# Cached attention of a hybrid decoder step: value products of a sequence in eight parts instead of one run

## The chip, the cores and the metric

One core of one Trainium2 chip. The time is that of one execution of the whole kernel on the device, in microseconds (us); the kernel before took 3152.28 us, the median of 3 runs.

## What is computed

One inference step of a trunk with two layers: latent attention (MLA), a gated convolution FFN, an S5 state-space layer, a second FFN. The change lies in the attention of the decode batch: 8 sequences of 4 new tokens each, over 4096 cached positions in 32 pages of 128 rows. A page holds compressed latents of 256 numbers and a shared rotary key of 32.

```python
def mla_keys_values(ckv, kpe, w_kv_up, g_kn):
    kv = (ckv @ w_kv_up).reshape(ckv.shape[:-1] + (N_HEADS, QK_NOPE + V_HEAD))
    k_nope, v = kv[..., :QK_NOPE], kv[..., QK_NOPE:]
    k_pe = jnp.broadcast_to(kpe[..., None, :].astype(k_nope.dtype), k_nope.shape[:-1] + (QK_ROPE,))
    k = rmsnorm(jnp.concatenate([k_nope, k_pe], axis=-1), g_kn)
    return k, v
...
    def one_sequence(a):
        pt, q1, c1, r1 = a
        c_all = jnp.concatenate([ckv_pool[pt].reshape(past, KV_LORA).astype(c1.dtype), c1], axis=0)
        r_all = jnp.concatenate([kpe_pool[pt].reshape(past, QK_ROPE).astype(r1.dtype), r1], axis=0)
        k, v = mla_keys_values(c_all, r_all, *kv_w)
        return causal_attend(q1, k, v, q_pos, k_pos)
```

The kernel never forms the values: it takes the probabilities times the latents (32 columns of 8 heads by 4 tokens, by 256 numbers and a column of ones for the mass) and applies the value weights to the means at the end.

## The kernel before

`attend_cache` streams pages. `sequences` (L1153) runs a step for each sequence: steps 0 and 1 unrolled, 2 to 5 in a loop of two turns, 6 to 9 unrolled; steps 8 and 9 have no pages and only finish. Every engine runs the same order of pages, written out by hand in `stream` (L1163): `page(b, p)` for p = 0 to 31, and behind certain pages a piece of work on the sequence before, from a table `at`. Semaphores alone tie the engines together. Nothing is planned by a program.

For each page:
- SP (L1198) loads the latents into a ring of 16 pages and the rotary keys beside them, once TensorE (`page_done`) and POOL (`stored`, `kpe_sqd`) are through with the old contents.
- TensorE (`page`, L1288) first transposes the next page (two transposes, L1270), then waits for `cl_done` of this page and for `sq_done` and `s_kept` of the page two back, and makes 12 products of high and low halves (L1304 with 256 columns, L1306 with 288): the keys' nope parts and the scores. Behind pages with p % 4 = 1 comes the transpose of the next four rotary keys (L1280), behind those with p % 4 = 3 their scores (L1285).
- ScalarE copies the high half of the transposed page (`hi`, L1390), squares the keys of the page two back (L1397), and once in four pages copies rope scores, turns keys and takes a root (L1424).
- VectorE makes the low half (`lo`, L1502), adds up the scores (L1511) and the squares (L1512) of the page two back, and once in four pages scales a group (L1533, L1539, L1543, L1545).
- POOL squares the rotary keys (L1238) and copies the page from the ring into `cache` (L1239), which holds two sequences. Before page 0 of step b it waits for `pv_done` b - 1, since the half that it writes is read until then.

Behind pages 1 to 15 of step b, the softmax of sequence b - 1 is finished: last group (`begin`, L1547), top over a column and over a row, shift, and the exponentials on ScalarE behind page 15 (L1435). `probs` then holds the probabilities. Behind page 31, TensorE runs `values(b)` (L1327): 32 products of 32 columns of `probs` by the 257 columns of a cached page, page pg into strip pg % 4 of the bank `misc` (rows of 32), then one product for the 4 new tokens (L1336), which gives `pv_done`. In the next step, VectorE copies the bank (`keep_part`, L1588), and the mass (L1344), the mean and its transposition (L1351) follow behind pages 1 to 6. Other work in `misc` stands behind pages 3, 5, 8 and 11 (`sum_mass`, `turn_mean`, `turn_top`, `spread_top`).

Step 8 has no pages: there the pieces for sequence 7 follow each other directly, and `values(8)` after them.

Of the kernel before, what the change touches and what calls it, by code (L numbers as in the profile page):

```python
# [37 lines left out]
TS = NSEQ * NDEC  # L38
# [5 lines left out]
H, QL, KVL, NOPE, ROPE, VH = 8, 384, 256, 64, 32, 64  # L44
# [4 lines left out]
NPAGE = PAST // PAGE  # L49
# [19 lines left out]
def in_range(i, lag, n):  # L69

    return not isinstance(i, int) or 0 <= i - lag < n
# [478 lines left out]

LD, AR, AI, DT, MAG, TH, N1, R, HALF, SN, SH, LR1, DEN, CR, CI, X1, X2, CO = range(18)
MUL, ADD, SUB = ALU.mult, ALU.add, ALU.subtract
# [46 lines left out]
class Preparation:  # L599
# [59 lines left out]
    def functions(self, act):  # L659
# [3 lines left out]
        nc.scalar.activation(v[:, SN, :], v[:, R, :], ACT.Sin).then_inc(self.funcs_done, 1)  # L663
        nc.scalar.activation(v[:, SH, :], v[:, HALF, :], ACT.Sin).then_inc(self.funcs_done, 1)

# [24 lines left out]
    def arguments(self, pool):  # L690
# [12 lines left out]
        ts(c(R), c(R), 3.1415925, ALU.min, -3.1415925, ALU.max)  # L703
        self.nc.gpsimd.tensor_scalar(c(HALF), c(R), 0.5, None, MUL).then_inc(self.args_done, 1)

# [323 lines left out]
def attend_cache(nc, io, consts, keep, o_new):  # L1029
# [9 lines left out]
    qT_s, kT_s, c_new = keep["qT_s"], keep["kT_s"], keep["c_new"]  # L1039
    QC = H * NDEC  # L1040
# [2 lines left out]
    NG = NPAGE // GP  # L1043
    RG = 4
    NS = P // QC
    HALF = H * NOPE // 2
    with ExitStack() as ctx:
        def sb(name, shape, dt=F32):
            return ctx.enter_context(nc.sbuf_tensor("ca_" + name, shape, dt))

        def ps(name, shape):
            return ctx.enter_context(nc.psum_tensor("ca_" + name, shape, F32))

        def sem(name):
            return ctx.enter_context(nc.semaphore("ca_" + name))
# [3 lines left out]

        wa_hi = sb("wa_hi", [P, KK, HALF], F32R)  # L1060
        wa_lo = sb("wa_lo", [P, KK, HALF], F32R)
        wb_hi = sb("wb_hi", [P, 2, KK, HALF + QC], F32R)
        wb_lo = sb("wb_lo", [P, 2, KK, HALF + QC], F32R)
# [3 lines left out]
        probs = shared[:, 0:(NPAGE + 1) * QC].rearrange("p (n c) -> p n c", c=QC)  # L1067
# [25 lines left out]
        part = sb("part", [P, KVL + 1])  # L1093
# [7 lines left out]
        misc = ps("misc", [P, 512])  # L1101
# [21 lines left out]
        stored = sem("stored")  # L1123
# [16 lines left out]
        p_done = sem("p_done")  # L1140
        pv_done = sem("pv_done")
# [21 lines left out]
        def stream(b, page, at):  # L1163

            for p in range(NPAGE):
                if not isinstance(b, int) or b < NSEQ:
                    page(b, p)
                if p in at:
                    at[p](b)
# [74 lines left out]
        def _(pe):  # L1244
            pe.wait_ge(w_in, 16)

            for h in range(H):
                for k in range(KK):
                    mm = nc.tensor.transpose(kn[0:NOPE, k, h // 4, (h % 4) * P:(h % 4 + 1) * P], w_kv[:, k, h, 0:NOPE], ident[:, :])
            mm.then_inc(wk_turned, 1)  # L1250
            pe.wait_ge(wkT_kept, 2)
            for h in range(H):
                for k in range(KK):
                    mm = nc.tensor.matmul(misc[:, (k * H + h) * TS:(k * H + h + 1) * TS], wkT[:, h, k * P:(k + 1) * P],
                                          qT_s[0:NOPE, h, :], start=True, stop=True)
            mm.then_inc(qc_done, 1)
            for h in range(H):
                mm = nc.tensor.matmul(rope_bank[0:TS, h * TS:(h + 1) * TS], kT_s[:, h, :], qT_s[:, h, :], start=True, stop=True)
# [65 lines left out]
                    pe.wait_ge(diag_done, b)  # L1324
                    nc.tensor.matmul(misc[:, 0:QC], ones[0:QC, :], top_diag[:, :], start=True, stop=True).then_inc(top_spread, 1)

            def values(b):  # L1327

                if in_range(b, 1, NSEQ):
                    pe.wait_ge(p_done, b)  # L1330
                    pe.wait_ge(stored, b * NPAGE)
                    for pg in range(NPAGE):
                        strip = slice(pg % NS * QC, (pg % NS + 1) * QC)
                        mm = nc.tensor.matmul(misc[strip, 0:KVL + 1], probs[:, pg, :], cache[:, (b - 1) % 2, pg, :],
                                              start=(pg < NS), stop=(NPAGE - NS < pg), tile_position=(0, strip.start))
                    mm = nc.tensor.matmul(misc[0:QC, 0:KVL + 1], probs[0:TS, NPAGE, :], c_new[:, :], start=False, stop=True)  # L1336
                    mm.then_inc(pv_done, 1)

            def sum_mass(b):

# [15 lines left out]
            rope_scores(0, 0)  # L1356

            def step(b):
                stream(b, page, {3: sum_mass, 5: turn_mean, 8: turn_top, 11: spread_top})
                values(b)  # L1360

            sequences(pe, step)
            pe.wait_ge(mean_kept, NSEQ)
            for h in range(H):
                for k in range(KK):
                    mm = nc.tensor.matmul(kn[0:TS, 0, 0, h * VH:(h + 1) * VH], mean_cT[:, k, h, :, :].rearrange("p b t -> p (b t)"),
                                          w_kv[:, k, h, NOPE:], start=(k == 0), stop=(k == KK - 1))
# [84 lines left out]
        def _(dve):  # L1452
# [25 lines left out]
            nc.vector.tensor_tensor(gather[:, 0, :], ident[:, 0:QC], ident[:, QC:2 * QC], ALU.add)  # L1478
            for g in range(2, NS):
                dve.drain()  # L1480
                nc.vector.tensor_tensor(gather[:, 0, :], gather[:, 0, :], ident[:, g * QC:(g + 1) * QC], ALU.add)
            dve.drain()
            for g in range(1, NS):
                copied = nc.vector.tensor_copy(gather[:, g, :], gather[:, 0, :])
# [1589 lines left out]
def build(nc, io):  # L3074
# [9 lines left out]
    with ExitStack() as ctx:  # L3084
        def sb(name, shape, stack=ctx):
            return stack.enter_context(nc.sbuf_tensor(name, shape, F32))

        consts = make_constants(nc, ctx)
        resid = sb("resid", [P, KT, T])
        prep_dram = nc.dram_tensor("s5_prep", [P, PREP], F32, kind="Internal").ap()  # L3090
        with ExitStack() as mixer:
            keep = {"qT_s": sb("qT_s", [QKH, H, TS], mixer), "kT_s": sb("kT_s", [QKH, H, TS], mixer),
                    "c_new": sb("c_new", [TS, KVL + 1], mixer)}
            o_all = keep["o_all"] = sb("o_all", [P, TP // P, H * VH], mixer)
            o_new = sb("o_new", [TS, H * VH], mixer)
            with ExitStack() as prompt:
                keep["qT"] = sb("qT", [QKH, H, TP], prompt)
                keep["kT"] = sb("kT", [QKH, H, TP], prompt)
                keep["v_all"] = sb("v_all", [P, TP // P, H * VH], prompt)
                project(nc, io, resid, consts, keep)  # L3100
                attend_prompt(nc, io, consts, keep, o_all, prep_dram)
            attend_cache(nc, io, consts, keep, o_new)
            add_attention(nc, io, consts, resid, o_all, o_new)
        clear_semaphores()
        inv = sb("inv", [P, T])
        ffn(nc, io, consts, resid, inv, 0, True)
        s5_layer(nc, io, consts, resid, inv, prep_dram)
        clear_semaphores()
        ffn(nc, io, consts, resid, inv, 1, False)
        write_out(nc, io, consts, resid)  # L3110
# [50 lines left out]
```

## Time and profile before

| | |
|---|---|
| median of 3 runs (lowest to highest) | 3152.28 us (3148.0 to 3152.99) |
| time of the profiled execution | 3163.95 us |
| its span | 3162.0 us |
| granted TensorE clock over the span, share of full | 0.966 |
| cached attention, first key product to the end of its last copy | some 448 to 1001 us of the span |
| TensorE busy | 2949.9 us (93%) |
| VectorE busy | 1933.8 us (61%) |

The profile is of one execution. Engines are written PE (TensorE's products), PEld (its weight loads), DVE (VectorE), ACT (ScalarE), POOL (GpSimd), SP. Times in the rows below are us from the start of the span; L and a number is a line of the kernel before. An fp32 product is two records, a round each.

### The profile page before, as it was taken

Reading aid. Unit: us, or ns where it says so; the run is one execution under the profiler, and the core shown is the slowest. Engines: PE = TensorE matmul, PEld = TensorE weight load, DVE = VectorE, ACT = ScalarE, POOL = GpSimd, SP = SyncE. Lnnn points to the kernel's source line nnn. Section 1 sums busy time; section 2 is a strip of 40 time slices with the busy share of each in tenths; the row PEclk is TensorE's granted clock in tenths of the full one; section 3 lists DMA queues with packets and bytes.
Section 4 is the critical chain, followed back from the end, with each engine's and each line's share of the span. In section 5 each row is a group of like instructions: output and inputs, shape, how many; then the busy total and the mean of one; then the engine's idle time right before and its main releaser. Section 6 shows DMA issues by size and latency. Waiting matters only on the chain. (4 is left out here: it accounts for less than half of the span.)

```text
span 3162.0 us, 54664 instructions
## 1 busy us (share of the span) xinstructions
PE 2949.9 (93%) x19178; PEld 2759.6 (87%) x19178; DVE 1933.8 (61%) x3776; ACT 968.6 (31%) x1717; POOL 451.2 (14%) x652
## 2 busy tenths in 40 slices
PE   7978979999998899999999978987989999999998
PEld 4646669989996799999999978977988999999998
DVE  2446658777775565666666576853247665666665
ACT  3434335555553322222222232212123212222221
POOL 1004212122220000000000017640000000000000
PEclk9989989999998999999999998988989999999999
DMA  3110023222220111111111133325111111111111
GB/s 103 33 22 1 34 61 80 73 74 68 72 74 33 33 61 41 51 42 46 53 40 40 34 115 69 84 49 174 47 33 60 41 47 40 47 46 46 50 37 67
DMA packets 262505, 175.44 MB, mean 55 GB/s; under 512 B 77961, under 2 KB 247642, under 8 KB 262058
## 3 DMA queue, kind: packets, MB, share of 16 engines
q1 hardware_dynamic: 262314, 173.03, 18.9%
q8 instruction: 103, 1.69, 0.2%
q14 instruction: 88, 0.72, 0.1%
HBM read 150.54 MB, written 22.29 MB: 55 GB/s over the span
## 5 line engine op out<-in xcount | busy, mean ns | idle before, releaser
L1607 PE MATMUL f_up<-f_h_hi,f_wu_hi 128*128 128x352 f32 x2112 | 459.4, 326 | 33.5 <-DVE f_wu_lo L2066 33.5
L1607 PE MATMUL f_up<-f_h_hi,f_wu_lo 128*128 128x352 f32 x2112 | 456.9, 324 | 0.0
L1607 PE MATMUL f_up<-f_h_lo,f_wu_hi 128*128 128x352 f32 x2112 | 456.4, 324 | 0.0
L1607 PEld LDWEIGHTS f_up<-f_h_hi,f_wu_hi 128*128 128x128 f32 x2112 | 361.2, 190 | 36.3 <-DVE f_wu_lo L2066 36.3
L1607 PEld LDWEIGHTS f_up<-f_h_hi,f_wu_lo 128*128 128x128 f32 x2112 | 364.2, 189 | 0.0
L1607 PEld LDWEIGHTS f_up<-f_h_lo,f_wu_hi 128*128 128x128 f32 x2112 | 360.2, 188 | 0.0
L1985 ACT ACTIVATE f_conv<-f_u_row,f_taps 128x1056 f32<-128x1056 f32 x88 | 111.9, 1271 | 754.8 <-DVE f_u_row L2100 754.8
L2169 DVE TENSOR_TENSOR resid<-resid,f_down 128x352 f32<-128x352 f32 x528 | 271.7, 519 | 108.5 <-PE f_down L1934 105.4
L1934 PE MATMUL f_down<-f_a_hi,f_wd_hi 128*128 (+1 forms) x960 | 317.4, 331 | 6.2 <-DVE resid L2169 5.8
L1934 PE MATMUL f_down<-f_a_hi,f_wd_lo 128*128 (+1 forms) x960 | 309.6, 322 | 0.0
L1934 PE MATMUL f_down<-f_a_lo,f_wd_hi 128*128 (+1 forms) x960 | 309.4, 322 | 0.0
L2100 DVE TENSOR_TENSOR f_u_row<-f_up,inv 128x1056 f32<-128x1056 f32 x88 | 110.5, 1256 | 288.0 <-PE f_up L1607 287.5
L1866 POOL TENSOR_TENSOR f_wd_lo<-f_wd,f_wd_hi 128x1024 fp32r<-128x1024 f32 x40 | 95.7, 2392 | 1269.8 <-ACT f_wd_hi L1976 1269.8
L2130 DVE SCALAR_TENSOR_TENSOR f_conv<-f_u_row,f_taps,f_conv 128x512 f32<-128x512 f32 x176 | 203.7, 1188 | 11.7 <-issue 2.6
L1934 PEld LDWEIGHTS f_down<-f_a_hi,f_wd_hi 128*128 128x128 f32 x960 | 180.3, 188 | 22.5 <-DVE resid L2169 14.6
L2116 DVE SCALAR_TENSOR_TENSOR f_conv<-f_u_row,f_taps,f_conv 128x512 f32<-128x512 f32 x176 | 129.0, 765 | 106.4 <-ACT f_u_new L1987 106.4
L1934 PEld LDWEIGHTS f_down<-f_a_lo,f_wd_hi 128*128 128x128 f32 x960 | 181.0, 189 | 0.0
L1934 PEld LDWEIGHTS f_down<-f_a_hi,f_wd_lo 128*128 128x128 f32 x960 | 180.7, 188 | 0.0
L1304 PE MATMUL ca_kn<-ca_wa_hi,ca_cT_hi 128*128 128x256 f32 x512 | 157.7, 323 | 17.3 <-DVE ca_scores L1511 16.7
L1512 DVE TENSOR_REDUCE ca_ssum<-ca_sq 128x8 f32<-128x512 f32 x256 | 173.8, 679 | 0.0
L1502 DVE TENSOR_TENSOR ca_cT_lo<-ca_tc,ca_cT_hi 128x256 fp32r<-128x256 f32 x256 | 107.7, 421 | 90.9 <-ACT ca_cT_hi L1390 87.6
L1397 ACT ACTIVATE ca_sq<-ca_kn 128x512 f32<-128x512 f32 x256 | 152.6, 596 | 1.6 <-PE ca_kn L1306 1.6
(393 smaller groups left out, 5781.7 us busy)
## 6 DMA issues: line engine op xcount, KB each, us to landing
f_wu<-ffn_w_up SPq DMA_DIRECT2D x88, 512.0 KB, 3.9
ca_ring<-cache_ckv SPq DMA_DIRECT2D x256, 128.0 KB, 2.0
f_wd<-ffn_w_down SPq DMA_DIRECT2D x44, 512.0 KB, 4.1
sg_w<-ssm_w_out SPq DMA_DIRECT2D x16, 512.0 KB, 3.7
s_spill<-resid SPq DMA_DIRECT2D x8, 528.0 KB, 6.8
s_u<-sm_ut SPq DMA_DIRECT2D x8, 528.0 KB, 2.7
sg_y_raw<-s_y SPq DMA_DIRECT2D x8, 528.0 KB, 5.8
resid<-s_spill SPq DMA_DIRECT2D x8, 528.0 KB, 7.9
```

The costliest lines, as they stand in the source:

```text
L1304: nc.tensor.matmul(kn[:, p % 2, 0, 0:HALF], c[:, p % 2, k * P:(k + 1) * P], wa[:, k, :], start=(x == 0 and k == 0), stop=(x == 2 and k == ...
L1397: nc.scalar.activation(sq[:, p % 2, :].rearrange("p (a c) -> p a c", a=2), kn[:, p % 2, :, 0:HALF], ACT.Square).then_inc(sq_done, 1)
L1502: nc.vector.tensor_tensor(cT_lo[:, p % 2, :], tc[:, p % 2, 0:KVL], cT_hi[:, p % 2, :], ALU.subtract).then_inc(cl_done, 1)
L1512: nc.vector.tensor_reduce(ssum[:, b % 2, p, :], sq[:, p % 2, :].rearrange("p (h d) -> p h d", h=H), AXX, ALU.add).then_inc(ss_done, 1)
L1607: mm = nc.tensor.matmul(out(c), w, x(c), start=(first and n == 0), stop=(last and n == 2))
L1866: nc.gpsimd.tensor_tensor(lo[:, jj, :], wd[:, :], hi[:, jj, :], ALU.subtract).then_inc(wd_lo_done, 1)
L1934: mm = nc.tensor.matmul(down[:, x % 2, 0:CH], w[:, jj, m * P:(m + 1) * P], a[:, chunk(c)], start=(jj == 0 and q == 0), stop=(jj == GJ - 1 ...
L1985: nc.scalar.activation(conv[:, half, :], u_row[:, half, 2:], ACT.Identity, bias=taps[:, 3, bass.ds(t, 1)], scale=taps[:, 2, bass.ds(t, 1)])
L2100: nc.vector.tensor_tensor(u_row[:, half, 2:].rearrange("p (c n) -> p c n", c=NCH), up[:, half, :, 0:CH], inv[:, :].rearrange("p (c n) -> p ...
L2116: nc.vector.scalar_tensor_tensor(out=c[:, own], in0=u_row[:, half, own.start + 1:own.stop + 1], scalar=w[1], in1=c[:, own], op0=ALU.mult, ...
L2130: nc.vector.scalar_tensor_tensor(out=c[:, own], in0=u_row[:, half, own], scalar=w[0], in1=c[:, own], op0=ALU.mult, op1=ALU.add)
L2169: nc.vector.tensor_tensor(cur, cur, down[:, x % 2, 0:CH], ALU.add).then_inc(added, 1)
```

## The change

`values` gets a part number. Part 0 waits as the run did; each part makes the products of four pages, one for each strip, and the last also that of the new tokens. The parts stand behind pages 18 to 25 of the next sequence. Nothing else is altered. In step 8, which has no pages, the eight parts follow each other.

```diff
+    VPARTS = 8
...
-            def values(b):
+            def values(b, part):
 
                 if in_range(b, 1, NSEQ):
-                    pe.wait_ge(p_done, b)
-                    pe.wait_ge(stored, b * NPAGE)
-                    for pg in range(NPAGE):
+                    if part == 0:
+                        pe.wait_ge(p_done, b)
+                        pe.wait_ge(stored, b * NPAGE)
+                    each = NPAGE // VPARTS
+                    for pg in range(part * each, (part + 1) * each):
                         strip = slice(pg % NS * QC, (pg % NS + 1) * QC)
                         mm = nc.tensor.matmul(misc[strip, 0:KVL + 1], probs[:, pg, :], cache[:, (b - 1) % 2, pg, :],
                                               start=(pg < NS), stop=(NPAGE - NS < pg), tile_position=(0, strip.start))
-                    mm = nc.tensor.matmul(misc[0:QC, 0:KVL + 1], probs[0:TS, NPAGE, :], c_new[:, :], start=False, stop=True)
-                    mm.then_inc(pv_done, 1)
+                    if part == VPARTS - 1:
+                        mm = nc.tensor.matmul(misc[0:QC, 0:KVL + 1], probs[0:TS, NPAGE, :], c_new[:, :], start=False, stop=True)
+                        mm.then_inc(pv_done, 1)
...
             def step(b):
-                stream(b, page, {3: sum_mass, 5: turn_mean, 8: turn_top, 11: spread_top})
-                values(b)
+                at = {3: sum_mass, 5: turn_mean, 8: turn_top, 11: spread_top}
+                for part in range(VPARTS):
+                    at[18 + part] = lambda b, part=part: values(b, part)
+                stream(b, page, at)
```

TensorE's order behind page 31 of a looped step, before; `ca_misc` is the bank of the value products, `ca_shared` the probabilities, `ca_tc` the transposed page:

```order
L1306 MATMUL ca_kn<-ca_wb_hi,ca_cT_lo 128x288
L1284 REGISTER_ALU
L1285 ISA
L1285 MATMUL ca_rope_bank<-ca_q_diag,ca_kpeT 128x128
L1334 MATMUL ca_misc<-ca_cache,ca_shared 32x257 x32
L1336 MATMUL ca_misc<-c_new,ca_shared 32x257
L1270 MATMUL ca_tc<-ident,ca_ring 128x128 x2
```

The same place with the change (all lines are one higher here, those behind `values` four):

```order
L1307 MATMUL ca_kn<-ca_wb_hi,ca_cT_lo 128x288
L1285 REGISTER_ALU
L1286 ISA
L1286 MATMUL ca_rope_bank<-ca_q_diag,ca_kpeT 128x128
L1271 MATMUL ca_tc<-ident,ca_ring 128x128 x2
L1295 REGISTER_ALU
L1300 ISA
L1305 MATMUL ca_kn<-ca_wa_hi,ca_cT_hi 128x256
```

The run of 32 and the product behind it are gone from here, and the transposes of the next page follow the rope scores.

Behind page 25 with the change, TensorE, the last of the eight parts (behind pages 18 to 24 stands the L1337 row alone):

```order
L1307 MATMUL ca_kn<-ca_wb_hi,ca_cT_lo 128x288
L1281 MATMUL ca_rope_bank<-ident,ca_kpe 128x128
L1337 MATMUL ca_misc<-ca_cache,ca_shared 32x257 x4
L1340 MATMUL ca_misc<-c_new,ca_shared 32x257
L1271 MATMUL ca_tc<-ident,ca_ring 128x128 x2
```

Each part stands between the key products of its page and the transposes of the page after the next. The orders of the other engines are the same as before.

## Rows read from the trace of the kernel before

**Rows 1.** The page: busy us (share of the span) x instructions.
```profile
PE 2949.9 (93%) x19178; PEld 2759.6 (87%) x19178; DVE 1933.8 (61%) x3776; ACT 968.6 (31%) x1717; POOL 451.2 (14%) x652
```

**Rows 2.** Windows view: PE, PEld, DVE, ACT, POOL busy; clock, DMA share, GB/s.
```profile
571.00:977.00 406.00, 389.65 (x3289) 368.57 (x3291) 311.29 (x890) 218.85 (x551) 85.13 (x240) 1.00 0.26 68
```

**Rows 3.** Waits view, 571 to 977 us: engine, line, releaser: total us, times, longest.
```profile
POOL ca_kpe_sq L1238 <- PE ca_misc L1336: 156.8, 6, 26.8
PEld ca_kn L1304 <- DVE ca_cT_lo L1502: 19.0, 25, 1.3
PE ca_kn L1304 <- DVE ca_scores L1511: 13.3, 16, 1.1
```

**Rows 4.** Timeline of PE, a run behind page 31: start, us, engine, line, idle before.
```profile
843.02 0.38 PE L1285 MATMUL ca_rope_bank<-ca_q_diag,ca_kpeT 128*128 x2
843.34 3.67 PE L1334 MATMUL ca_misc<-ca_cache,ca_shared 128*32 128x257 f32 x64
846.94 0.62 PE L1336 MATMUL ca_misc<-c_new,ca_shared 32*32 32x257 f32 x2
847.49 0.44 PE L1270 MATMUL ca_tc<-ident,ca_ring 128*128 128x128 f32 x2
847.68 0.37 PE L1304 MATMUL ca_kn<-ca_wa_hi,ca_cT_hi 128*128 128x256 f32 x1
```

**Rows 5.** Timeline of PE, pages 22 and 23 of the same step.
```profile
826.45 0.30 PE L1306 MATMUL ca_kn<-ca_wb_hi,ca_cT_lo 128*128 128x288 f32 x1
826.58 0.38 PE L1270 MATMUL ca_tc<-ident,ca_ring 128*128 128x128 f32 x2
826.72 0.36 PE L1304 MATMUL ca_kn<-ca_wa_hi,ca_cT_hi 128*128 128x256 f32 x1
...
828.30 0.38 PE L1285 MATMUL ca_rope_bank<-ca_q_diag,ca_kpeT 128*128 x2
828.52 0.38 PE L1270 MATMUL ca_tc<-ident,ca_ring 128*128 128x128 f32 x2
828.79 0.36 PE L1304 MATMUL ca_kn<-ca_wa_hi,ca_cT_hi 128*128 128x256 f32 x1
```

**Rows 6.** Timeline around the ends of pages 18 and 19 of the same step.
```profile
816.40 1.28 ACT L1424 ACT_TABLE_LOAD   x1
...
817.63 0.38 PE L1270 MATMUL ca_tc<-ident,ca_ring 128*128 128x128 f32 x2
...
819.14 0.36 PE L1304 MATMUL ca_kn<-ca_wa_hi,ca_cT_hi 128*128 128x256 f32 x1 [1.13 <-DVE ca_scores L1511]
...
820.95 0.38 PE L1270 MATMUL ca_tc<-ident,ca_ring 128*128 128x128 f32 x2
...
821.43 0.36 PE L1304 MATMUL ca_kn<-ca_wa_hi,ca_cT_hi 128*128 128x256 f32 x1
```

**Rows 7.** Timeline of PE, from step 0 to step 1, where no run stands.
```profile
509.07 0.38 PE L1270 MATMUL ca_tc<-ident,ca_ring 128*128 128x128 f32 x2
509.68 0.36 PE L1304 MATMUL ca_kn<-ca_wa_hi,ca_cT_hi 128*128 128x256 f32 x1 [0.23 <-DVE ca_scores L1511]
```

**Rows 8.** Timeline of PE and DVE behind the last page of all.
```profile
976.50 0.30 PE L1306 MATMUL ca_kn<-ca_wb_hi,ca_cT_lo 128*128 128x288 f32 x1
976.73 3.67 PE L1334 MATMUL ca_misc<-ca_cache,ca_shared 128*32 128x257 f32 x64
...
977.57 0.68 DVE L1512 TENSOR_REDUCE ca_ssum<-ca_sq 128x8 f32<-128x512 f32 x1
980.99 0.43 DVE L1588 COPY ca_part<-ca_misc 128x257 f32<-128x257 f32 x1 [2.74 <-PE ca_misc L1336]
```

**Rows 9.** Timeline of DVE and POOL, pages 3 and 7 of step 6.
```profile
853.19 1.44 POOL L1239 COPY ca_cache<-ca_ring 128x256 f32<-128x256 f32 x4
853.74 1.02 DVE L1543 TENSOR_TENSOR ca_scores<-ca_scores,ca_rms 128x128 f32<-128x128 f32 x1
...
862.06 0.29 DVE L1543 TENSOR_TENSOR ca_scores<-ca_scores,ca_rms 128x128 f32<-128x128 f32 x1
```

## The prediction

> **What bounds the kernel now.** I read the page's busy shares first: TensorE is busy 93% of the span, VectorE 61%, ScalarE 31% [rows 1]. Then the windows view of the cached attention, the only stage the change touches. From 571 to 977 us (sequences 2 to 7) TensorE is busy 389.65 of 406 us, VectorE 311.29, at a granted clock of 1.00 [rows 2]. So this part is bound by TensorE, with VectorE close behind; in the tail after the last page, steps follow each other singly (below). The waits view gives what TensorE does not use: over these 406 us it waits 13.3 us for L1511 (the sum of scores), and its weight loads 19.0 us for L1502 (the low half of a latent page); these overlap in part [rows 3]. Work put into such a wait is free. Work put anywhere else in the paged part is paid for in full, wherever it stands. The question is therefore how many of the eight places hold a wait, and what it costs to stop the page products eight times instead of once.
>
> **What is removed: one run per sequence.** The timeline shows the run behind page 31. From the rope scores at 843.02 to the first key product of the next page at 847.68 are 4.66 us [rows 4]. The same passage without a run needs 0.22 us from rope scores to transposes (828.30 to 828.52) and 0.14 us from transposes to key product (826.58 to 826.72) [rows 5], so 0.36. The run costs 4.66 - 0.36 = **4.30 us**. It divides so:
> - entry: the first L1334 comes 0.32 us behind the rope scores, where the transposes come after 0.22: 0.10
> - 64 records, four strips at a time, so 16 rounds, in the 3.60 us from 843.34 to L1336 at 846.94: 0.225 a round, with the step to the single product in it
> - L1336, two rounds: 0.45
> - exit: L1336 and what follows it fill 0.55 us up to the transposes, so 0.10 beyond its rounds, and the key product comes 0.19 behind the transposes, not 0.14: together 0.15.
>
> **What is added: eight parts.** A part is entry 0.10, two rounds 0.45, exit 0.15: **0.70 us**. That the entry costs as much behind a key product is seen behind the last page: L1306 to L1334 is 0.23, L1306 to the transposes elsewhere 0.13 [rows 5, 8]. The last part carries L1336 as well, 0.45. Together 8 x 0.70 + 0.45 = 6.05, or 1.75 us more TensorE time per sequence than the run: seven more entries and exits of 0.25.
>
> Two rules of the Trainium skill speak against the change here. "TensorEngine Tiling (Array Packing)", Key Properties, says that a change of tiling mode drains the engine; the trace agrees, with 0.10 to go in and 0.15 to come out. "TensorE: Matmul & The Clock Gate", Single matmul latency, gives a lone matmul (398 + N) / 2.4 ns; if each switch cost all of the fixed 166 ns, a part would be an estimated 0.45 + 0.33 = 0.78, and the total below, which holds 49 such parts, 3.9 us larger. The rows show less, so the sum goes by them.
>
> **What the parts fall into.** Behind page 18 ScalarE loads a table (1.28 us, L1424) before it can pass on the next page, and the key product comes 1.51 us behind the transposes, against 0.14 [rows 6]: 1.37 us of wait, which hides the first part wholly (0.70). Behind page 19 that distance is 0.48, so 0.34 hidden (VectorE's L1511 is late). Behind page 23, as behind every page with p % 4 = 3, it is 0.27, so 0.13 hidden [rows 5]. At pages 20, 21, 22, 24 and 25 TensorE runs without a wait. Exposed: 6.05 - 0.70 - 0.34 - 0.13 = **4.88 us**.
>
> **What the run covered.** Today ScalarE and VectorE finish the last pages while it runs; without it the next sequence meets VectorE at work. The one boundary without a run, from sequence 0 to 1, shows that: 0.61 us from transposes to key product, against 0.14 [rows 7]: **0.47 us** new. Then VectorE still owes the squares of page 30 (L1512, 0.68 [rows 8]) when it enters the stretch of pages 1 to 5. Against that POOL, which waits 156.8 us in six waits for the end of the run [rows 3], no longer copies 16 pages at a stroke there; beside those copies L1543 takes 1.02 us on VectorE, elsewhere 0.29 [rows 9]. Its wait will now end behind page 25. I set lag and relief against each other and take zero. The bounds are +0.68 (all of that turns into a wait) and -0.73 (all of the longer L1543 was a wait), each six times: +4.1 and -4.4.
>
> "SBUF — State Buffer", Who interferes with whom, in the Trainium skill says that a VectorE instruction with two SBUF inputs is held up by a GpSimd instruction that reads SBUF; the pair of durations of L1543 agrees. By that rule alone the relief would be the full 0.73.
>
> **Six boundaries** (sequences 1 to 6): 4.88 - 4.30 + 0.47 = +1.05 each, **+6.3**. One of them is the loop's way back. TensorE's sequencer now reaches the branch earlier by the run's instructions, so I take the wait for the branch as it is, give or take 1 us.
>
> **The last pages.** The run of sequence 6 stands behind the last page of all, and the tail's chain waits for it: VectorE has finished the last sums by 978.25 and copies the product (L1588) at 980.99, after 2.74 us of idle time [rows 8]. That run is now in pages 18 to 25 as well: 4.88 - 2.74 = **+2.1**. Sequence 7's own products have no next sequence; its eight parts follow each other directly, as one run. SP's queue issues the same DMAs in the same order; POOL's copies come earlier, and nobody waited for them.
>
> **Sum.** 6.3 + 2.1 = +8.4. The profiled execution (3163.95 us, span 3162.0) would come to 3172.4. It lies 11.7 above the median of the three runs, 3152.28, which would come to **3160.7 us**. With x for the price of a part the sum is 49x - 25.9: each of seven sequences has seven parts that the table load doesn't hide, and 25.9 holds what is removed and hidden. It is zero at x = 0.53.
>
> **Rivals.**
> - *Hidden switches* (faster). If the strip weights go in while the last key product still streams, and the next weights while the strips do, a part costs its bare rounds, x = 0.45, and the sum is -3.8: 3148.5. With all of POOL's relief, -8.2: 3144.1. It decides at x = 0.53. For it: weight loads are busy 87% beside products at 93% [rows 1], so elsewhere they overlap. Against it: all entries and exits of the runs show the same gaps.
> - *VectorE takes over*. If every sequence enters pages 1 to 5 late and the lag goes on, +8.4 + 4.1: 3164.8. For it: the waits for L1502 and L1511 are already VectorE's. Against it: the lag at the start of a sequence is already priced once, in the 0.47.
> - *Full drains*. Each switch costs a whole passage through the array; an exit then delays the transposes and what follows. Half as much again on the 0.25 is x = 0.825: +14.5, 3166.8. Against it: the measured 0.10 and 0.15. The Trainium skill's page "TensorE: Matmul & The Clock Gate" points this way, by the estimate above.
> - *Relief, or more waits than counted*. If the contention was itself what TensorE waited for, or later parts fall into waits, +8.4 - 4.4 = +4.0 down to 0: 3152 to 3156. For it: the waits of rows 3 are up to 5.4 us a sequence, of which only 1.37 + 0.34 lie where I counted. Against it: from page 20 to 25 the timeline shows pages like those of rows 5, so the rest lies where no part stands.
>
> **Chances and range.** Forecast (+6.3 to +11) 0.41; VectorE's lag (beyond +11) 0.11; full drains 0.08; relief or more waits (-6.3 to +6.3) 0.31; hidden switches together with relief (below -6.3) 0.09. A measurement of this kernel can tell about 0.2%, 6.3 us, from no change: slower 0.60, within 0.31, faster 0.09. The range runs from 3152.5 (the lower end of the relief) to 3168 (lag or drains, and 1.2 us for the spread of the medians).
>
> **What would show it.** In the new profile: eight groups of eight L1337 records per sequence, each with an entry of 0.10 and an exit of 0.15; behind page 18 the key product still 1.5 us behind the moment the page products end; page distances from 20 to 25 longer by 0.70; the passage from page 31 to the next sequence 4.30 - 0.47 = 3.83 us shorter; POOL's wait for the products at about half; the tail's L1588 within 0.3 us of the last sums, with some 2.7 us less from the last key product to the end of the stage. I am wrong if a part costs under 0.5 us, if waits at pages 1 to 5 change by more than 1 us a sequence, or if a wait appears at pages 26 to 31, where POOL's copies now fall.

## The result and the profile after

| | before | after |
|---|---|---|
| median of 13 runs each, us | 3151.3 (3147.0 to 3160.37) | 3162.09 (3157.03 to 3176.24) |
| profiled execution, us | 3163.95 | 3159.03 |
| its span, us | 3162.0 | 3157.0 |
| attention stage in it, us | 552.5 | 560.4 |

The changed kernel takes 1.0039 times the time of before, interval 1.0026 to 1.0052: slower beyond the noise, though by far less than 2%. By the medians that is 10.8 us, by the ratio 12.3. The forecast was slower by 8.4.

The two profiled executions alone would say the opposite, 5 us faster (the prediction's 3172.4 us for the profiled execution missed by 13). So the sums below are made in the **attention stage**: from the first key product of page 0 to the end of the last copy of the new tokens' outputs (`o_new`). It takes 7.9 us longer. All that lies outside it is the same program in both kernels and came out 13 us apart, 2609.4 and 2596.6 us; from the end of the stage on, the time at half clock was 137.8 us in the one and 117.2 in the other. Over the thirteen profiles of this and the other versions that rest ran from 2591 to 2609 us.

The page as a whole tells little, since the work is the same. Against [rows 1], first line of the page, busy us (share) and instructions:

```profile
PE 2948.4 (93%) x19178; PEld 2745.2 (87%) x19178; DVE 1933.1 (61%) x3776; ACT 971.5 (31%) x1717; POOL 450.4 (14%) x652
```

The windows view of sequences 2 to 7, columns as in [rows 2], is 416.1 us long where it was 406. TensorE's idle time fell from 16.4 to 12.7 us and its busy time rose by 13.8: it is busier and later.

```profile
572.90:989.00 416.10, 403.43 (x3320) 368.18 (x3319) 312.53 (x901) 224.10 (x559) 82.41 (x230) 1.00 0.26 67
```

The waits view from 572 to 989 us answers [rows 3]. The weight loads wait 11.2 us for the low half of a page where it was 19.0, the key products 10.4 us for the scores where it was 13.3. POOL's waits for the value products are shorter, 78.4 us in five where it was 156.8 in six (95.2 with the sixth, which lies ahead of this window). No engine's wait names POOL; what its copies do to VectorE comes below.

```profile
POOL ca_kpe_sq L1239 <- PE ca_misc L1340: 78.4, 5, 16.4
...
PEld ca_kn L1305 <- DVE ca_cT_lo L1508: 11.2, 14, 1.1
...
PE ca_kn L1305 <- DVE ca_scores L1517: 10.4, 18, 1.2
```

**The parts.** TensorE's timeline of pages 18 and 19 in step 5, columns as in [rows 4], with ScalarE's table load (from ScalarE's timeline) first; the products of the pages between are left out:

```profile
822.21 1.28 ACT L1430 ACT_TABLE_LOAD   x1
...
823.30 0.29 PE L1307 MATMUL ca_kn<-ca_wb_hi,ca_cT_lo 128*128 128x288 f32 x1
823.53 0.64 PE L1337 MATMUL ca_misc<-ca_cache,ca_shared 128*32 128x257 f32 x8
824.10 0.44 PE L1271 MATMUL ca_tc<-ident,ca_ring 128*128 128x128 f32 x2
824.95 0.35 PE L1305 MATMUL ca_kn<-ca_wa_hi,ca_cT_hi 128*128 128x256 f32 x1 [0.41 <-DVE ca_scores L1517]
...
826.54 0.38 PE L1286 MATMUL ca_rope_bank<-ca_q_diag,ca_kpeT 128*128 x2
826.85 0.64 PE L1337 MATMUL ca_misc<-ca_cache,ca_shared 128*32 128x257 f32 x8
827.42 0.44 PE L1271 MATMUL ca_tc<-ident,ca_ring 128*128 128x128 f32 x2
827.62 0.37 PE L1305 MATMUL ca_kn<-ca_wa_hi,ca_cT_hi 128*128 128x256 f32 x1
```

Behind page 18 the key product used to wait 1.13 us [rows 6]; it now waits 0.41, and the page takes 3.10 us before and after: the first part is free. Behind page 19 the part stands between rope scores (826.54) and key product (827.62), 1.08 us where [rows 5] have 0.49 at page 23; of it 0.31 is the way in, 0.57 the part, 0.20 from transposes to key product. A passage without a part has 0.22 and 0.14. So a part is 0.57 + 0.09 + 0.06 = **0.72 us**. Behind page 25, same view:

```profile
841.77 0.27 PE L1281 MATMUL ca_rope_bank<-ident,ca_kpe 128*128 128x128 f32 x1
841.97 0.64 PE L1337 MATMUL ca_misc<-ca_cache,ca_shared 128*32 128x257 f32 x8
842.54 0.62 PE L1340 MATMUL ca_misc<-c_new,ca_shared 32*32 32x257 f32 x2
843.09 0.44 PE L1271 MATMUL ca_tc<-ident,ca_ring 128*128 128x128 f32 x2
843.28 0.37 PE L1305 MATMUL ca_kn<-ca_wa_hi,ca_cT_hi 128*128 128x256 f32 x1
```

The boundary from step 5 to 6, where [rows 4] have the run, 4.66 us from rope scores to key product. Now it is 0.86, with VectorE named as the one waited for:

```profile
853.85 0.38 PE L1286 MATMUL ca_rope_bank<-ca_q_diag,ca_kpeT 128*128 x2
854.07 0.38 PE L1271 MATMUL ca_tc<-ident,ca_ring 128*128 128x128 f32 x2
854.71 0.36 PE L1305 MATMUL ca_kn<-ca_wa_hi,ca_cT_hi 128*128 128x256 f32 x1 [0.26 <-DVE ca_scores L1517]
```

**Every page at once.** The distance between the first key products of a page and of the next, read from TensorE's timeline, adds up to the whole step. Mean over the regular steps 2, 5 and 6 (1 has no run in front of it; 3 and 4 lie at the loop's turn), us, good to 0.01; pages not named differ by under 0.05:

| page | 1 | 3 | 19 | 20 | 21 | 22 | 23 | 24 | 25 | 27 | 31 | step |
|---|---|---|---|---|---|---|---|---|---|---|---|---|
| before | 2.23 | 2.37 | 2.24 | 1.72 | 1.84 | 1.72 | 2.07 | 1.73 | 1.83 | 2.07 | 6.25 | 67.03 |
| after | 1.89 | 2.12 | 2.66 | 2.44 | 2.56 | 2.44 | 2.67 | 2.44 | 3.10 | 1.99 | 2.45 | 67.74 |

Pages 19 to 25 give +5.16, page 31 -3.80, pages 1, 3 and 27 -0.67: together +0.7, the difference of the steps. The whole stage: step 0 +0.5 (no part stands there; its first page varies from 2.60 to 3.15 us over the profiles), step 1 +1.38, 2 +1.22, 3 +1.08, 4 +1.39, 5 +0.31, 6 +0.61, sequence 7 +4.47 up to its last key product and -3.05 behind it. Sum +7.9.

The tail in VectorE's timeline: where the copy of the product waited 2.74 us [rows 8], it now follows the last sums at once.

```profile
989.66 0.68 DVE L1518 TENSOR_REDUCE ca_ssum<-ca_sq 128x8 f32<-128x512 f32 x1
990.26 0.42 DVE L1594 COPY ca_part<-ca_misc 128x257 f32<-128x257 f32 x1
```

### The profile page after: what moved, and what is told of

Same layout as the page of the kernel before. It is cut to its first block and busy times, and to the rows that moved or that the text cites. A ratio compares the mean times of both kernels' runs of the same rounds, so it can differ in the third digit from the quotient of the medians.

```text
span 3157.0 us, 54664 instructions
## 1 busy us (share of the span) xinstructions
PE 2948.4 (93%) x19178; PEld 2745.2 (87%) x19178; DVE 1933.1 (61%) x3776; ACT 971.5 (31%) x1717; POOL 450.4 (14%) x652
## 5 line engine op out<-in xcount | busy, mean ns | idle before, releaser
L1940 PEld LDWEIGHTS f_down<-f_a_hi,f_wd_hi 128*128 128x128 f32 x960 | 180.8, 188 | 22.4 <-DVE resid L2175 14.5
```

The costliest lines, as they stand in the source:

```text
L1940: mm = nc.tensor.matmul(down[:, x % 2, 0:CH], w[:, jj, m * P:(m + 1) * P], a[:, chunk(c)], start=(jj == 0 and q == 0), stop=(jj == GJ - 1 ...
```

## The experiments

Theories. **S**: a stop of the page products costs 0.25 us whatever stands in it, so the time goes by the number of stops, less the waits that they happen to fill. **V**: what costs is the pause at the end of a sequence that VectorE and ScalarE lose; then any version without a run behind page 31 is as slow. In all kernels below the products keep their order; only the places differ, by a table of (page, first group, last group), a group being four pages. The edit to the kernel before, with one table per experiment:

```diff
+    VALUES = ((25, 0, 8),)
...
-            def values(b):
+            def values(b, first, last):
...
-                    pe.wait_ge(p_done, b)
-                    pe.wait_ge(stored, b * NPAGE)
-                    for pg in range(NPAGE):
+                    if first == 0:
+                        pe.wait_ge(p_done, b)
+                        pe.wait_ge(stored, b * NPAGE)
+                    for pg in range(first * NS, last * NS):
...
-                    mm = nc.tensor.matmul(misc[0:QC, 0:KVL + 1], probs[0:TS, NPAGE, :], c_new[:, :], start=False, stop=True)
-                    mm.then_inc(pv_done, 1)
+                    if last * NS == NPAGE:
+                        mm = nc.tensor.matmul(misc[0:QC, 0:KVL + 1], probs[0:TS, NPAGE, :], c_new[:, :], start=False, stop=True)
+                        mm.then_inc(pv_done, 1)
...
-                stream(b, page, {3: sum_mass, 5: turn_mean, 8: turn_top, 11: spread_top})
-                values(b)
+                at = {3: sum_mass, 5: turn_mean, 8: turn_top, 11: spread_top}
+                for p, first, last in VALUES:
+                    at[p] = lambda b, first=first, last=last: values(b, first, last)
+                stream(b, page, at)
```

Results, us. Step is the mean of steps 2, 5 and 6; it leaves out the loop's turn and the tail, where the granted clock differs from execution to execution (below). Each ratio, with its 95% interval, is to runs of the kernel before taken in the same series; their medians were 3151.3 to 3152.2. No version differs by 2%, so what follows rests on the intervals and on the steps.

| version | median (runs) | ratio to before | stage | step |
|---|---|---|---|---|
| before | 3151.3 (13) | | 552.5 | 67.03 |
| the change | 3162.09 (13) | 1.0039 [1.0026, 1.0052] | 560.4 | 67.74 |
| the change again | 3164.07 (5) | 1.0039 [1.0026, 1.0052] | 562.9 | 67.74 |
| one run, page 25 | 3155.88 (11) | 1.0012 [1.0003, 1.0021] | 553.6 | 66.74 |
| one run, page 18 | 3140.88 (6) | 0.9963 [0.9948, 0.9977] | 543.2 | 65.29 |
| the same again | 3145.33 (12) | 0.9978 [0.9965, 0.9991] | 543.9 | 65.31 |
| two, 18 and 19 | 3147.04 (12) | 0.9988 [0.9976, 1.0001] | 550.3 | 65.74 |
| four, 18 to 21 | 3153.77 (11) | 1.0006 [0.9996, 1.0016] | 553.5 | 66.28 |
| eight, 24 to 31 | 3161.5 (10) | 1.0029 [1.0018, 1.004] | 564.1 | 68.62 |
| one run, page 15 | 3147.61 (10) | 0.9986 [0.9968, 1.0003] | 546.1 | 65.83 |
| halves, 15 and 18 | 3140.62 (6) | 0.9956 [0.9941, 0.9972] | 540.7 | 64.57 |
| the same again | 3140.51 (5) | 0.9954 [0.9941, 0.9967] | 540.6 | 64.56 |
| page 18, new tokens at 31 | 3143.03 (7) | 0.9968 [0.9954, 0.9982] | 542.8 | 65.26 |

### One run behind page 25

`VALUES = ((25, 0, 8),)`

> All 32 products and L1336 as one run behind page 25, none behind page 31. Theory S (the change costs its seven more mode switches of 0.25 us a sequence, less what waits hide): the run costs its 4.3 us as before, the passage from page 31 is 3.8 us shorter, POOL's relief gives some 0.6 back, the last sequence pays 4.3 and saves 2.7: within 3 us of the kernel before, so some 10 us below the eight parts. Rival V (what costs is that VectorE and ScalarE lose the pause at the end of a sequence): as slow as the eight parts, +8 us or more.

Measured: ratio 1.0012, a step of 66.74, 0.29 less than before. Page 25 takes 6.13 us, its old 1.83 and exactly the run's 4.30, page 31 2.46. **V falls** as the main cause: this version has no pause at the end of a sequence either. What the missing pause costs is the 0.5 us of wait in page 31 (2.46 for the 1.95 of before without the run), and shorter pages 1 and 3 give 0.60 back. The run is worth the same wherever no wait lies. The change differs from this version only in the number of stops and in the waits that its parts at pages 18, 19 and 23 fill, and is 1.00 us a step slower. S had said within 3 us of before and some 10 below the eight parts: the stage is 1.1 above before and 6.8 below the change, the median 4.0 above and 6.2 below, so the gain over the eight parts was forecast too large.

### One run behind page 18, twice

`VALUES = ((18, 0, 8),)`

> The whole run behind page 18. S: as behind page 25, but 1.37 us there, 0.34 behind page 19 and 0.13 behind page 23 are waits that the run fills: 1.8 us less in each of 7 sequences, so -10 to -13 us against the kernel before. If only the length of a part counts and waits can't be filled: as the run behind page 25. V: +8 us.

TensorE's timeline of step 5, page 18:

```profile
808.24 0.37 PE L1305 MATMUL ca_kn<-ca_wa_hi,ca_cT_hi 128*128 128x256 f32 x1
...
809.92 3.67 PE L1336 MATMUL ca_misc<-ca_cache,ca_shared 128*32 128x257 f32 x64
813.52 0.62 PE L1339 MATMUL ca_misc<-c_new,ca_shared 32*32 32x257 f32 x2
814.07 0.44 PE L1271 MATMUL ca_tc<-ident,ca_ring 128*128 128x128 f32 x2
814.26 0.37 PE L1305 MATMUL ca_kn<-ca_wa_hi,ca_cT_hi 128*128 128x256 f32 x1
```

The run is the same 3.67 + 0.62 as in [rows 4], but the page takes 6.03 us (808.24 to 814.26, rounded) where it took 3.10: 2.93 for a run worth 4.30. The wait of 1.37 us is filled, as [rows 6] had it. Page 19 gets its own wait back too, 1.95 us against 2.24, presumably since VectorE catches up during the run. The 0.13 that S also expected at page 23 did not come (2.07 as before). The stage is 9.3 us under before, the median 11.0: S holds, and whoever says that waits can't be filled is refuted.

> One run behind page 18 once more. S: stage 543 us, median 9 to 12 us below the kernel before, 17 us and more below the eight parts.

The repetition gives 65.31 a step and 543.9 for the stage. Its median lies 4.5 us higher than the first; the two intervals overlap (0.9948 to 0.9977, 0.9965 to 0.9991), and both lie below 1. By its median it is 6.3 us under before, where 9 to 12 were expected, and 18.7 under the change, as expected.

### Two parts, four parts

`VALUES = ((18, 0, 4), (19, 4, 8))` and `VALUES = ((18, 0, 2), (19, 2, 4), (20, 4, 6), (21, 6, 8))`

> Two parts of 16 pages, behind pages 18 and 19. S: one more switch pair than the single run behind page 18, 0.25 us in each of 7 sequences: +1.8 us against it. V: no difference from the single run.

> Four parts of eight pages, behind pages 18 to 21. S: three more switch pairs than the single run (0.75 us), and the first part, 1.15 us, leaves 0.22 us of the wait behind page 18 unfilled: 0.97 us in each of 7 sequences, +6.8 us against the single run behind page 18, so -4 to -6 us against the kernel before. V: as slow as the eight parts.

Per step against the one run: +0.45 with two parts, +0.99 with four (the change, with eight, +2.45). The step with four is what S says; with two it is 0.2 more than one stop, of which 0.13 is a longer wait at page 23. Medians and stages came out higher than expected. The stage with two is +7.1 over the one run for a forecast of +1.8, but 4.0 of that lie at the loop's turn, where the way back took 7.19 us instead of 5.53 and the next two pages 6.03 instead of 3.72, and 0.5 in the tail; 2.6 are left for all steps. The stage with four is +10.3 for a forecast of +6.8: 2.2 of it lie at the loop's turn (5.42, and 6.06 for the next two pages) and 0.7 in the tail. Those two pages took 5.93 in the repetition of the one run too, so they are no property of the parts. Against before, the four were expected 4 to 6 us faster and are not: stage +1.0, ratio 1.0006. Two and four can't be told from before by their times alone, since both intervals hold 1.

### Eight parts behind pages 24 to 31

`VALUES = ((24, 0, 1), (25, 1, 2), (26, 2, 3), (27, 3, 4), (28, 4, 5), (29, 5, 6), (30, 6, 7), (31, 7, 8))`

> The eight parts behind pages 24 to 31 instead of 18 to 25. S (switches paid, less the waits that the places hold): no part falls into the wait behind page 18 (0.71) or 19 (0.34), only that behind page 27; the wait at the start of the next sequence (0.4) is filled instead, but POOL's 16 pages at a stroke come back (0.6): +0.7 to +1.2 us in each of 6 sequences against the eight parts at 18 to 25, so the stage from first key product to last copy grows from 560.4 to some 564 us, +12 us against the kernel before. V (the missing pause at the end of a sequence is what costs): faster than the parts at 18 to 25, since the last pages get pauses again.

68.62 a step, +0.88 against the change, and a stage of 564.1, both as S forecast: the wait at page 18 stays empty. The distances from page 24 on are 2.44, 2.56, 2.44, 2.67, 2.44, 2.56, 2.44, 3.21. Six of them are the bare page and 0.70 to 0.73, now at other pages than in the change: **the price of a part does not hang on the place**. Page 31 holds a part and the new tokens' product, 1.27 us together at page 25 of the change, and takes 3.21: 1.26 over the 1.95 of a boundary without any wait. The boundary's 0.5 is filled, as behind the run.

### One run behind page 15

`VALUES = ((15, 0, 8),)`

> One run behind page 15. S: fills 0.8 of the wait behind page 15, leaves 1.37 behind page 18 and 0.24 behind 19: 0.8 us more than one run behind page 18 in each of 7 sequences, stage 543.2 + 5.5 = 549 us. If a run behind 18 is good for another reason than the wait there, no difference.

65.83 a step, 0.54 above page 18. Page 15 has the other table load (the exponentials), and its wait hides 1.03 of 4.30: 6.38 us where it took 3.11. S had put that at 0.8. The stage came out at 546.1 instead of 549, also because its tail is of the short sort (22.4 us against 24.7, below). Its interval holds 1, so the times alone don't tell it from before.

### Half the run in each wait, twice

`VALUES = ((15, 0, 4), (18, 4, 8))`

> Two parts of 16 pages, behind pages 15 and 18, the two places where ScalarE loads a table. S: the first fills some 0.8 of the 1.04 us of wait behind page 15 (0.2 goes to the exponentials), the second the 1.37 us behind page 18 and what is left behind 19; one more switch pair, 0.25: 0.6 us less than one run behind page 18 in each of 7 sequences, stage 543.2 - 4 = 539 us, median some 3137 us. If the wait for the exponentials is longer than that (they end with page 15), no gain over the single run.

ScalarE's and TensorE's timelines at page 15 of step 5:

```profile
802.16 1.28 ACT L1440 ACT_TABLE_LOAD   x1
803.45 1.09 ACT L1440 ACTIVATE ca_shared<-ca_scores 128x1056 f32<-128x1056 f32 x1
```

```profile
802.56 0.36 PE L1305 MATMUL ca_kn<-ca_wa_hi,ca_cT_hi 128*128 128x256 f32 x1
...
804.14 0.38 PE L1286 MATMUL ca_rope_bank<-ca_q_diag,ca_kpeT 128*128 x2
804.60 1.94 PE L1336 MATMUL ca_misc<-ca_cache,ca_shared 128*32 128x257 f32 x32
806.47 0.44 PE L1271 MATMUL ca_tc<-ident,ca_ring 128*128 128x128 f32 x2
806.66 0.36 PE L1305 MATMUL ca_kn<-ca_wa_hi,ca_cT_hi 128*128 128x256 f32 x1
```

The products start at 804.60, 0.46 behind the rope scores instead of 0.31: they wait for the exponentials, which end at 804.54. Even so page 15 takes 4.10 us where it took 3.11, so 0.99 for a half worth 2.05 (8 rounds and a stop of 0.25), and page 18 4.29 where it took 3.10, 1.19 for a half worth 2.50. One more stop costs 0.25 and fills over 1 us of wait: 64.57 a step, 0.72 under the one run.

> Two parts behind pages 15 and 18 once more. S: 0.7 us less per sequence than one run behind page 18, so stage 538 to 541 us and a median 2 to 5 us below that kernel's. If the first tie of the two medians was no chance: within 1 us of it.

The repetition agrees to 0.1 us in stage and median. This is the **fastest version**, 11 to 12 us under the kernel before by both medians and 21 to 24 under the change. The first stage, 540.7, is 1.7 above the 539 that S had. Against the one run behind page 18 the step says 0.7 us less, both times. The medians tie at first (3140.88 there, 3140.62 here) and are 4.8 apart in the repetitions (3145.33, 3140.51), within the 2 to 5 expected; the intervals of the two kernels overlap both times. So the step shows that gain and the medians alone do not.

### The new tokens' product behind page 31

`VALUES = ((18, 0, 8), (31, 8, 9))`, with the products of the pages ended at `min(last * NS, NPAGE)` and the single product under `if last * NS > NPAGE`. This holds POOL back until the end of the sequence, as before, without a run there.

> One run behind page 18, but the product of the new tokens, which releases POOL, apart behind page 31. It brings back POOL's copies of 16 pages at a stroke at the start of a sequence. Relief is real: the passages behind pages 1 and 3 are longer again by 0.35 and 0.2 to 0.5 us, L1543's counterpart takes up to 1 us there; a switch pair (0.25) more, and some 0.4 of the wait at the end of page 31 filled: +0.4 to +0.6 us in each of 6 sequences, stage some 546 us. If POOL's copies had nothing to do with it: the passages behind pages 1 and 3 stay at 1.83 and 2.12, stage within 1 us of 543.2.

The forecast cost of 0.4 to 0.6 us a step did not come: 65.26 against 65.29, stage 542.8. By the stage alone the rival, that POOL's copies had nothing to do with it, would have won; the pages say otherwise. Moving the product takes 0.55 from page 18 (5.48 against 6.03), which the forecast had left out, and adds 0.14 to 0.23 at page 31 (2.64) and on average 0.34 at page 1 (2.18 in step 5, 2.32 in 6). TensorE at page 1 of step 6, then POOL's timeline from the end of step 5:

```profile
850.53 0.36 PE L1305 MATMUL ca_kn<-ca_wa_hi,ca_cT_hi 128*128 128x256 f32 x1 [0.24 <-DVE ca_scores L1516]
```

```profile
846.44 0.40 POOL L1239 TENSOR_TENSOR ca_kpe_sq<-ca_kpe 128x128 f32<-128x128 f32 x1 [24.01 <-PE ca_misc L1339]
846.79 1.42 POOL L1240 COPY ca_cache<-ca_ring 128x256 f32<-128x256 f32 x4
848.17 0.40 POOL L1239 TENSOR_TENSOR ca_kpe_sq<-ca_kpe 128x128 f32<-128x128 f32 x1
848.51 1.43 POOL L1240 COPY ca_cache<-ca_ring 128x256 f32<-128x256 f32 x4
849.90 0.40 POOL L1239 TENSOR_TENSOR ca_kpe_sq<-ca_kpe 128x128 f32<-128x128 f32 x1
850.24 1.43 POOL L1240 COPY ca_cache<-ca_ring 128x256 f32<-128x256 f32 x4
854.09 0.40 POOL L1239 TENSOR_TENSOR ca_kpe_sq<-ca_kpe 128x128 f32<-128x128 f32 x1 [2.42 <-DMA ca_kpe<-cache_kpe]
```

With POOL's copies back at the start of the sequence the wait at page 1 is back, while in every version whose products end by page 25 page 1 takes 1.83 or 1.84 in step 5. VectorE's timeline shows what the copies lengthen, here:

```profile
848.88 0.41 DVE L1538 TENSOR_TENSOR ca_rms<-ca_ssum,ca_ssum_pe 128x32 f32<-128x32 f32 x1
849.22 0.41 DVE L1557 COPY ca_scores<-ca_s_new 32x32 f32<-32x32 f32 x1
```

and at the same place of the one run behind page 18:

```profile
840.57 0.19 DVE L1538 TENSOR_TENSOR ca_rms<-ca_ssum,ca_ssum_pe 128x32 f32<-128x32 f32 x1
840.68 0.16 DVE L1557 COPY ca_scores<-ca_s_new 32x32 f32<-32x32 f32 x1
```

The copy behind them, L1558, takes 0.42 against 0.16: 0.73 us more for the three. It is 0.42 or 0.43 in six of its eight times here, 0.43 in six of eight in the kernel before, and 0.16 in seven of eight with the one run. **That part of the relief is POOL's doing.** Page 3 did not come back (2.12, as in the change), and POOL's rows say why: it makes three strokes of four copies, until 851.67, and then waits for a DMA. The VectorE instruction of [rows 9] comes at 852.53, on an idle POOL, and takes 0.29. In the kernel before POOL goes on to a fourth stroke without a wait, and the instruction meets it [rows 9]. The version with parts 24 to 31 also has three strokes there and a wait of 1.57, and page 3 at 2.12.

### The change once more

> The changed kernel itself once more, beside the next two on the same chip. S: stage from first key product to last copy 560 to 561 us in the profile again, and a median 8 us above the kernel before if the remaining 3 us of the first comparison were chance of the other stages; if they belong to the change, 10 to 12 us again.

The medians are 12.4 us apart, with the same ratio and interval as the first time, near the 10 to 12 us that were expected if the remaining 3 us belong to the change. But the stage is longer than expected too, so this doesn't settle it. The profile has the same step to the hundredth, 67.74. Its stage is 2.4 us longer than the first, 2.2 of it in the tail. The windows view tells why (columns as in [rows 2]; the clock is the third figure from the end). The change, first execution, its tail:

```profile
990.00:995.00 5.00, 1.78 (x7) 1.33 (x7) 3.17 (x12) 1.13 (x3) 0.00 (x0) 0.69 0.00 2
995.00:1000.00 5.00, 1.89 (x14) 1.09 (x18) 1.77 (x4) 1.78 (x2) 0.00 (x0) 0.50 0.01 3
1000.00:1005.00 5.00, 4.60 (x58) 1.96 (x50) 0.36 (x1) 0.00 (x0) 0.00 (x0) 0.79 0.00 0
```

The same kernel, this execution:

```profile
996.00:1001.00 5.00, 1.84 (x14) 1.08 (x18) 1.82 (x4) 1.82 (x2) 0.00 (x0) 0.50 0.01 3
1001.00:1006.00 5.00, 5.00 (x56) 2.28 (x48) 0.00 (x0) 0.00 (x0) 0.00 (x0) 0.54 0.00 0
```

In both, TensorE runs at 1.2 GHz (0.50) through the stretch in which it has 1.84 to 1.89 us of work. In the first it had 1.78 us of work in the stretch before, in which the clock fell (0.69). In the dense work that follows it returns to 2.4 GHz early in the first (0.79 over the stretch) and late in the second (0.54). Over the twelve profiles without a run behind page 31 the tail comes in two sorts, 22.4 to 22.7 us and 24.7 to 25.3, and one kernel shows both.

## Why the prediction was right, point by point

- **What bounds the stage**: right. TensorE's idle time fell, its time rose, the stage is longer.
- **The run costs 4.30**: confirmed at page 25, 6.13 - 1.83, to the hundredth.
- **A part costs 0.70**: 0.70 to 0.73 at every page without a wait, in the change and at other pages in the version with parts 24 to 31. x = 0.53, where the sign turns, was never near. The runs give 0.25 for the way in and out. "TensorEngine Tiling (Array Packing)", Key Properties, of the Trainium skill says that a change of tiling mode drains the engine; the trace agrees. By the whole fixed time of the Trainium skill's "TensorE: Matmul & The Clock Gate", Single matmul latency, a part was an estimated 0.78; no row shows that much.
- **Exposed 4.88 of 6.05**: measured 5.16. Page 18 hid its part wholly, as forecast. Behind page 19 the part cost 0.42 (forecast 0.36), page 23 0.60 (0.57), page 25 1.27 (1.15), the four others 0.72 (0.70). The largest error is the last part: L1340 adds 0.55 to a part, not the 0.45 of its two rounds, as if it were itself a step out of the strips: from the strips to it are 0.57 us, as many as from strips to transposes, and from it to the transposes 0.55 more.
- **Boundary wait 0.47**: page 31 takes 2.45 against the 1.95 expected without a wait (6.25 less 4.30), so 0.50.
- **Lag and relief set to zero: the mis-sized term.** VectorE's lag behind the boundary did not come. The relief did: -0.34 at page 1 and -0.25 at page 3, -0.59 a step, where the bound was -0.73. That the bound is near is in part luck. It was the lengthening of L1543 alone, which stands at page 3 and was long in four steps of six; the larger share, at page 1, comes from three other VectorE instructions (above). The -0.08 at page 27 is something else: in the version with four parts page 23 is the shorter one (1.94 for 2.07), in the one run behind page 25 it is page 27 again, so it goes with the last product and not with the start of the sequence. "SBUF — State Buffer", Who interferes with whom, in the Trainium skill says that a VectorE instruction with two SBUF inputs contends with a GpSimd instruction that reads SBUF; the trace agrees (0.41 against 0.19 for L1538). L1557 and L1558, copies with one input, grew as much. The relief holds in the steps that have a run in front of them: step 1 has none and shows the full +1.38, and at the loop's turn (step 4, +1.39) the first pages are set by the clock instead.
- **Six boundaries +6.3**: they sum to +5.99, 1.00 each. The exposed part was forecast 0.28 too low and the passage from page 31 won 0.15 less than forecast on average (only 3.21 at the loop's turn); the relief, with page 27 and on average over all six, made up 0.48. So the sum is right partly because errors cancel, which is luck.
- **The last sequence +2.1**: +4.47 - 3.05 = +1.4. The relief (0.71 at pages 1 and 3) is in the first term; the copy of the product comes that much earlier, and the whole tail, from the last page's first key product to the end, fell from 25.72 to 22.67, so 3.05 for the 2.74 forecast.
- **Rivals.** Hidden switches fell with x = 0.72. Full drains, with x = 0.825, fell too. VectorE taking over fell: the waits named for VectorE went down. Of "relief, or more waits than counted" the first half is true and the second not: pages 20 to 25 had no wait but the one counted at page 23.
- **The sum**: stage +7.9 for a forecast of +8.4, and 0.5 of the 7.9 is the chance of step 0. The medians say +10.8, the second series +12.4 with a stage of +10.3. Between stage and medians stay 2 to 3 us, 4.4 by the first ratio. The tail's two sorts (2.3 us apart) and the loop's turn can make such a difference, and so can the stages outside, but unprofiled runs have no trace: it stays open whether they belong to the change.

**Also open**: POOL's backlog at the end of a sequence is four strokes in most steps of the kernel before and three in the version with parts 24 to 31, though POOL waited longer there (27.85 us against 25.95). The fourth stroke waits for a DMA; why its load comes so much later was not tried.

## What to carry to other kernels

Work that is moved into another stream costs its bare time plus one stop at each place, here 0.25 us, and gets back only the waits it meets. So look for the waits first (here the two places where ScalarE loads a table, 1.04 and 1.37 us) and cut the work into as many pieces as there are such waits, not into even pieces: two halves in two waits gained 11 us where eight parts lost 11. And measure a change of this size in its own stage, page by page: the profiled executions as a whole had the wrong sign.

## What the runs showed of the hardware beside that

- The fall and the return of the clock differ from execution to execution of one kernel: 22.7 and 24.9 us for the same tail of the change. The first execution's clock fell 4.7 us behind the last page's first key product, the second's 6.7, and it came back some 2 us later too. The same at the loop's turn, where TensorE is idle for 2.1 to 2.5 us with no engine named (before, the change, both profiles of the one run behind page 18): the first two pages behind it took 5.1 us before and after, 5.9 in the second profile of the one run behind page 18, and 3.7 in the first, where the clock did not fall.
- One VectorE instruction can be held over a whole stroke of POOL's copies. The instruction of [rows 9] was long four times in the kernel before, 1.02 or 1.25 us, and each time it ended 0.13 to 0.14 us behind the last of POOL's four copies (854.76 against 854.63 in [rows 9]). The longer form cost page 3 0.55 us, the shorter 0.21. It need not be: in the change at page 19 of steps 6 and 7 it met the second of four copies behind a POOL wait for a DMA, took 0.45 and 0.43, and ended before the last two. What decides between the two was not tried. The Trainium skill's page "SBUF — State Buffer", Who interferes with whom, has the two sharing a read port. The rows agree.
- A lone product of 32 rows behind four strips costs 0.55 us where it follows them (page 18 with and without it, 6.03 and 5.48), and 0.14 to 0.23 at the boundary, where TensorE waits for VectorE anyhow.
